# The final norm beside the last block of the experts, with that block's own 128 rows normed on chip and scattered last

## The chip, the cores and the metric

The kernel runs on one core of a Trainium2 chip. The metric is the device time of one execution in microseconds (us); the median of the runs is compared. The engines are TensorE (PE, with its weight loads PEld), VectorE (DVE), ScalarE (ACT), GpSimd (POOL) and SyncE (SP), which here only issues DMAs. A `q` behind a name (SPq, POOLq) is that engine's queue of instructions.

## The reference

One step of a decoder layer over 1024 prompt rows and 64 sample rows of width 1024, all in float32. Behind the attention and the convolution come a mixture of experts and a last norm:

```python
def rmsnorm(x, g):
    xf = x.astype(jnp.float32)
    y = xf * lax.rsqrt(jnp.mean(xf * xf, axis=-1, keepdims=True) + RMS_EPS)
    return (y * g.astype(jnp.float32)).astype(x.dtype)
...
    hid = jax.nn.silu(jnp.einsum('nd,edf->nef', x, w_gate)) * jnp.einsum('nd,edf->nef', x, w_up)
    hid = hid * combine[..., None].astype(hid.dtype)
    y = jnp.einsum('nef,efd->nd', hid, w_down)
...
        yp = yp + hier_moe(rmsnorm(yp, norm_ffn[l]), ...)
        ys = ys + hier_moe(rmsnorm(ys, norm_ffn[l]), ...)
...
    y_prompt = rmsnorm(yp, norm_final)
    y_sample = rmsnorm(ys, norm_final)
```

Each row goes to two of 16 experts (`combine` is zero elsewhere). `y_prompt` and `y_sample` are the two outputs that this change touches.

## The kernel before

The program has four stages with a barrier between them: `project_in`, `attend`, `mix_out`, `experts`. `mix_out` leaves two tables in device memory: `x1_rows` (the rows before the mixture, to which the experts' results are added; the trace calls it x_rows) and `h_rows` (the normed rows, the experts' input). Both have 1088 rows and 128 spare ones. It then sorts the rows by expert into blocks of 128 slots. `ends[e]` is the first block of expert e (a small table of integers that each engine reads into registers), `slot_ids[:, b]` the row numbers of block b (empty slots point at spare rows), `slot_w[:, b]` the weights of its rows.

`experts` runs over the blocks, every expert with one or more. In a block:

- POOL copies the row numbers and gathers the rows of a coming block from `h_rows` by an indirect DMA into `landing` (L1915, L1918).
- DVE copies them to `rows` (L2002), PE turns them (L2057), ACT and DVE split them in a high and a low part (L1949, L2007).
- PE multiplies with the gate weights, then the up weights (L2065 to L2069), ACT and DVE form `hid` (L1961, L2020), PE turns it (L2090) and multiplies with the down weights into two PSUM tiles `y` (L2100 to L2105). The semaphore `downed` counts finished blocks.
- ACT and DVE each scale one half of `y` by `slot_w` into the tile `y_out` (L1977, L2034), once the scatter before has read it (`y_stored`), and POOL adds `y_out` to the rows of `x1_rows` by an accumulating indirect DMA (L1935).
- In the first block of an expert ACT and DVE also split the weights of the expert to come (`split_hi` L1783, `split_rest` L1788), and SP has its weights loaded into one of two sets of buffers (half 0 and half 1).

The scaling of `y` stands at the end of `block_step` on ACT and DVE. A loop (`expert_loops`) calls `block_step`; ahead of each expert's first block two registers are read from `ends`.

Behind the blocks stands the final norm. SP waits for all the scatters, then loads nine tiles of `x1_rows` (eight of 128 rows and one of 64) into the weight buffers of half 0, which the last expert doesn't use. ACT squares and sums each tile (L1990) and takes the root (L1993), DVE inverts it (L2048) and scales the tile (L2050), SP stores the tile to the output:

```python
            total = sp.value_load(ends[0:1, NE:NE + 1], min_val=NE, max_val=MAXB)
            sp.wait_ge(y_stored, 16 * total)
            for t in range(TT):
                n = tokens(t)
                sp.dma_start(x1[t][0:n, :], io["x1"][P * t:P * t + n, :]).then_inc(x_loaded[t], 16)
            for t in range(TT):
                sp.wait_ge(scaled, t + 1)
                sp.dma_start(io["y"][t], x1[t][0:tokens(t), :]).then_inc(out_stored, 16)
            sp.wait_ge(out_stored, 16 * TT)
```

With the inputs of this case there are 24 blocks; the last expert has one of them.

Of the kernel before, what the change touches and what calls it, by code (L numbers as in the profile page):

```python
# [22 lines left out]
I32 = mybir.dt.int32  # L23
U32 = mybir.dt.uint32
BF16 = mybir.dt.bfloat16
ALU = mybir.AluOpType
# [44 lines left out]
def tokens(t):  # L71
    return P if t < QT_N else NB * NT
# [1252 lines left out]
def mix_out(nc, io, keep):  # L1325
# [5 lines left out]
    with ExitStack() as stack:  # L1331
# [43 lines left out]
        ends_f = p.sb("ends_f", [P, NE + 1])  # L1375
# [149 lines left out]
        def _(dve):  # L1525
# [104 lines left out]
            step(nc.vector.tensor_copy(ends_f[:, 1:NE + 1], scan[:, 4, :]))  # L1630
            step(nc.vector.tensor_copy(ends[:, :], ends_f[:, :]))
# [27 lines left out]
            step(nc.vector.tensor_copy(slot_w[:, :], y[0][0][:, MAXB:2 * MAXB]))  # L1659
# [132 lines left out]
def experts(nc, io, keep):  # L1792
# [5 lines left out]
    with ExitStack() as stack:  # L1798
# [50 lines left out]
        stats = p.sb("statsf", [P, TT, 3])  # L1849
        eps = p.sb("epsf", [P, 1])  # L1850
        eps_set = p.sem("eps_setf")
        g_loaded = p.sem("g_loadedf")
        x_loaded = [p.sem(f"x_loadedf{t}") for t in range(TT)]
        out_stored = p.sem("out_storedf")
        squared = p.sem("squaredf")
# [28 lines left out]
        def _(sp):  # L1884
# [14 lines left out]
            total = sp.value_load(ends[0:1, NE:NE + 1], min_val=NE, max_val=MAXB)  # L1899
            sp.wait_ge(y_stored, 16 * total)  # L1900
            for t in range(TT):
                n = tokens(t)
                sp.dma_start(x1[t][0:n, :], io["x1"][P * t:P * t + n, :]).then_inc(x_loaded[t], 16)
# [6 lines left out]
        def _(pool):  # L1910
# [9 lines left out]

            gather(FIRST)
# [16 lines left out]

            block_step(FIRST)
            with pool.Fori(1, total) as b:  # L1940
                block_step(b)
            pool.wait_ge(y_stored, 16 * total)
            pool.wait_ge(gathered, 16 * total + 48)

        @block.scalar
        def _(act):
# [3 lines left out]

            def block_step(b, here=None, following=None):

                if here:
                    if b is not FIRST:
                        act.wait_ge(downed, b)
                    moe.split_hi(act, "down", *here, 0)
                    moe.split_hi(act, "down", *here, 1)
# [16 lines left out]
                act.wait_ge(downed, b + 1)  # L1974
                if b is not FIRST:
                    act.wait_ge(y_stored, 16 * b)
                nc.scalar.activation(y_out[:, 0:512], y[0][:, :], ACT.Copy, scale=slot_w[:, bass.ds(b, 1)]).then_inc(y_act, 1)  # L1977
# [4 lines left out]

            act.wait_ge(eps_set, 1)
            nc.scalar.activation(stats[:, 0, 1:2], eps[:, :], ACT.Sqrt, bias=eps[:, :]).then_inc(rooted, 1)
            for t in range(TT):
                n = tokens(t)
                act.wait_ge(x_loaded[t], 16)
                if t:
                    act.wait_ge(squared, t)
                nc.scalar.activation(squares[0:n, :], x1[t][0:n, :], ACT.Square, accum_out=stats[0:n, t, 0:1]).then_inc(squared, 1)  # L1990
                act.wait_ge(squared, t + 1)
                act.wait_ge(rooted, t + 1)
                nc.scalar.activation(stats[0:n, t, 1:2], stats[0:n, t, 0:1], ACT.Sqrt, bias=eps[0:n, :], scale=1.0 / D).then_inc(rooted, 1)  # L1993

        @block.vector
        def _(dve):
# [12 lines left out]

            def block_step(b, here=None, following=None):  # L2010
                if here:
# [19 lines left out]
                dve.wait_ge(downed, b + 1)  # L2031
                if b is not FIRST:
                    dve.wait_ge(y_stored, 16 * b)
                nc.vector.tensor_scalar(y_out[:, 512:D], y[1][:, :], slot_w[:, bass.ds(b, 1)], None, ALU.mult).then_inc(y_dve, 1)  # L2034
                fetch(b + 2)
# [7 lines left out]

            dve.wait_ge(g_loaded, 16)
            for t in range(TT):
                n = tokens(t)
# [3 lines left out]
                nc.vector.scalar_tensor_tensor(out=x1[t][0:n, :], in0=x1[t][0:n, :], scalar=stats[0:n, t, 2:3], in1=norm_g[0:n, :],  # L2050
                                               op0=ALU.mult, op1=ALU.mult).then_inc(scaled, 1)
# [63 lines left out]
def program(nc, ins, outs, upto=9):  # L2115
# [42 lines left out]
    yp = outs["y_prompt"].rearrange("o (t p) d -> (o t) p d", p=P)  # L2158
    io["y"] = [yp[t] for t in range(QT_N)] + [outs["y_sample"].rearrange("b t d -> (b t) d")]
    io["x1"] = nc.dram_tensor("x1_rows", (TOK + P, D), F32, kind="Internal").ap()  # L2160
    io["h"] = nc.dram_tensor("h_rows", (TOK + P, D), F32, kind="Internal").ap()
    with ExitStack() as stack:
        p = Pools(nc, stack)
        keep = {"ident": p.sb("ident", [P, P]), 
                "ends": p.sb("ends", [P, NE + 1], I32), "slot_ids": p.sb("slot_ids", [P, MAXB + 3], I32),
                "slot_w": p.sb("slot_w", [P, MAXB])}
# [63 lines left out]
```

## Time and profile before

| | |
|---|---|
| median of 3 runs | 1172.65 us (1171.95 to 1175.55) |
| the profiled execution | 1176.73 us, its span 1175.0 us |
| PE busy | 1058.8 us, 90% of the span |
| DVE, ACT, POOL busy | 588.0, 470.9, 137.4 us |
| granted TensorE clock, mean | 0.949 |

The span goes from the first to the last instruction. Times within it are counted from its start. Where several instructions of a kind stand in one row, the row gives the start of the first and their busy time together; "idle before" is the time for which the engine stood still ahead of it, with what ended that.

### The profile page before, as it was taken

Reading aid. Unit: us, or ns where it says so; the run is one execution under the profiler, and the core shown is the slowest. Engines: PE = TensorE matmul, PEld = TensorE weight load, DVE = VectorE, ACT = ScalarE, POOL = GpSimd, SP = SyncE. Lnnn points to the kernel's source line nnn. Section 1 sums busy time; section 2 is a strip of 40 time slices with the busy share of each in tenths; the row PEclk is TensorE's granted clock in tenths of the full one; section 3 lists DMA queues with packets and bytes.
Section 4 is the critical chain, followed back from the end, with each engine's and each line's share of the span. In section 5 each row is a group of like instructions: output and inputs, shape, how many; then the busy total and the mean of one; then the engine's idle time right before and its main releaser. Section 6 shows DMA issues by size and latency. Waiting matters only on the chain. (4 is left out here: it accounts for less than half of the span.)

```text
span 1175.0 us, 16330 instructions
## 1 busy us (share of the span) xinstructions
PE 1058.8 (90%) x5923; PEld 861.8 (73%) x5924; DVE 588.0 (50%) x972; ACT 470.9 (40%) x737; POOL 137.4 (12%) x133
## 2 busy tenths in 40 slices
PE   4999999999999998877999549999999999999970
PEld 4789999998566666446888438888888888888760
DVE  4421532010366563325335566665599976559634
ACT  5421101012466652224223224554387755546534
POOL 0000000000100000000000011212134332223220
PEclk8999999999699998998999759999999999999995
DMA  6325121112440008857322563688599976879538
GB/s 208 126 85 208 54 55 54 56 30 76 114 123 2 1 1 271 251 166 231 113 108 99 196 234 88 222 281 269 203 378 395 377 253 230 286 245 394 182 68 325
DMA packets 104161, 207.34 MB, mean 176 GB/s; under 512 B 12648, under 2 KB 47249, under 8 KB 104075
## 3 DMA queue, kind: packets, MB, share of 16 engines
q1 hardware_dynamic: 96764, 179.89, 43.3%
q0 software_dynamic: 7344, 26.74, 8.7%
q8 instruction: 33, 0.54, 0.2%
q14 instruction: 20, 0.16, 0.0%
HBM read 175.75 MB, written 36.55 MB: 181 GB/s over the span
## 5 line engine op out<-in xcount | busy, mean ns | idle before, releaser
L602 PE MATMUL bank<-xT_hi,w_hi 128*128 128x384 f32 (+1 forms) x432 | 94.7, 327 | 0.0
L602 PE MATMUL bank<-xT_rest,w_hi 128*128 128x384 f32 (+1 forms) x432 | 93.9, 325 | 0.0
L602 PE MATMUL bank<-xT_hi,w_rest 128*128 128x384 f32 (+1 forms) x432 | 93.9, 325 | 0.0
L1788 DVE TENSOR_TENSOR down_rest<-w_down,down_hi 128x2048 fp32r<-128x2048 f32 x32 | 71.8, 2286 | 19.0 <-ACT down_hi L1783 18.1
L2065 PE MATMUL gate<-gate_hi,rowsT_hi 128*128 128x512 f32 x192 | 77.1, 402 | 0.7 <-ACT rowsT_hi L1949 0.7
L2066 PE MATMUL gate<-gate_rest,rowsT_hi 128*128 128x512 f32 x192 | 77.8, 405 | 0.0
L2100 PE MATMUL y<-down_hi,hidT_hi 128*128 128x512 f32 x192 | 76.9, 401 | 0.0
L2066 PE MATMUL up<-up_rest,rowsT_hi 128*128 128x512 f32 x192 | 75.7, 394 | 0.0
L1935 POOL DMA_INDIRECT x_rows<-y_out,out_id x24 | 53.2, 2217 | 189.6 <-DVE rows L2002 172.6
L2065 PE MATMUL up<-up_hi,rowsT_hi 128*128 128x512 f32 x192 | 75.2, 392 | 0.0
L2101 PE MATMUL y<-down_rest,hidT_hi 128*128 128x512 f32 x192 | 74.9, 390 | 0.0
L1788 DVE TENSOR_TENSOR gate_rest<-w_gate,gate_hi 128x2048 fp32r<-128x2048 f32 x32 | 73.1, 2283 | 2.5 <-ACT gate_hi L1783 2.5
L602 PEld LDWEIGHTS bank<-xT_hi,w_rest 128*128 128x128 f32 x432 | 73.0, 188 | 0.0
L602 PEld LDWEIGHTS bank<-xT_hi,w_hi 128*128 128x128 f32 x432 | 72.7, 188 | 0.2
L602 PEld LDWEIGHTS bank<-xT_rest,w_hi 128*128 128x128 f32 x432 | 72.3, 188 | 0.0
L1788 DVE TENSOR_TENSOR up_rest<-w_up,up_hi 128x2048 fp32r<-128x2048 f32 x32 | 71.8, 2284 | 0.0
L1783 ACT ACTIVATE down_hi<-w_down 128x2048 fp32r<-128x2048 f32 x32 | 59.8, 1918 | 13.9 <-issue 13.9
L1783 ACT ACTIVATE up_hi<-w_up 128x2048 fp32r<-128x2048 f32 x32 | 61.3, 1919 | 0.1
L1783 ACT ACTIVATE gate_hi<-w_gate 128x2048 fp32r<-128x2048 f32 x32 | 61.0, 1907 | 0.0
L977 ACT ACTIVATE logit<-logit,neg_max 128x256 f32<-128x256 f32 (+7 forms) x80 | 52.2, 656 | 4.8 <-DVE neg_max L1046 4.8
L857 DVE COPY probsT<-turn 128x256 f32<-128x256 f32 (+4 forms) x60 | 28.5, 496 | 49.9 <-PE turn L1183 32.9
L1183 PE MATMUL turn<-ident,logit 128*128 128x128 f32 x276 | 50.8, 301 | 1.6 <-ACT logit L977 1.1
(285 smaller groups left out, 2059.0 us busy)
## 6 DMA issues: line engine op xcount, KB each, us to landing
w_gate<-in_w_gate SPq DMA_DIRECT2D x16, 2048.0 KB, 12.7
w_up<-in_w_up SPq DMA_DIRECT2D x16, 2048.0 KB, 12.8
w_down<-in_w_down SPq DMA_DIRECT2D x16, 2048.0 KB, 14.2
stage<-in_w_in SPq DMA_DIRECT2D x6, 1536.0 KB, 6.8
k_cache<-in_cache_b_k SPq DMA_DIRECT2D x8, 768.0 KB, 9.1
bias_scratch<-bias_one_row SPq DMA_DIRECT2D x1, 5800.0 KB
mixT<-in_x_prompt SPq DMA_DIRECT2D x8, 512.0 KB, 3.9
x<-in_x_prompt SPq DMA_DIRECT2D x8, 512.0 KB, 4.0
```

The lines of the kernel that those rows point to most:

```text
L602: ins = nc.tensor.matmul(bank[3 * (n % 2) + i][:, 0:m], w_tiles(wt, n // CH + 1)[:, k, cols], xt[:, k, c:c + m], start=(k == 0 and x == 0) ...
L857: ins = nc.vector.tensor_copy(out, src)
L977: nc.scalar.activation(logit[:, u % 4, 0:n], logit[:, u % 4, 0:n], ACT.Exp, bias=neg_max[:, u:u + 1], scale=-1.0, accum_out=denom[:, u:u + ...
L1183: ins = nc.tensor.transpose(bank[:, P * x:P * x + P], logit[:, u % 4, P * (k + x):P * (k + x) + P], ident[:, :])
L1783: self.nc.scalar.activation(self.hi[which][half][:, k, :], self.raw[which][half][:, k, :], ACT.Copy).then_inc(self.hi_made, 1)
L1788: self.nc.vector.tensor_tensor(self.rest[which][half][:, k, :], self.raw[which][half][:, k, :], self.hi[which][half][:, k, :].bitcast(F32) ...
L1935: nc.gpsimd.indirect_dma_start(out=io["x1"], out_offset=bass.IndirectOffsetOnAxis(ap=out_id[:, :], axis=0), in_=y_out[:, :], in_offset=Non ...
L2065: nc.tensor.matmul(out[:, :], rowsT_hi[:, k, :], hi[:, k, :], start=(k == 0), stop=False)
L2066: nc.tensor.matmul(out[:, :], rowsT_hi[:, k, :], rest[:, k, :], start=False, stop=False)
L2100: nc.tensor.matmul(y[j][:, :], hidT_hi[:, k, :], moe.hi["down"][half][:, k, cols], start=(k == 0), stop=False)
L2101: nc.tensor.matmul(y[j][:, :], hidT_hi[:, k, :], moe.rest["down"][half][:, k, cols], start=False, stop=False)
```

## The change

The final norm no longer waits for the last block. SP waits only for the scatter of the block before the last, and loads the nine tiles while the last block is worked on. The rows of the last block lack that block's sums at this time; they are normed and stored all the same. Beside this POOL gathers the last block's 128 rows from `x1_rows` into a tile `last_x` on chip. The last block's `y_out` is not scattered to `x1_rows`; DVE adds `last_x` to it, the rows go through the norm as a tenth tile, and when all nine stores are done POOL scatters them over the outputs, once with the row numbers for `y_prompt` and once for `y_sample` (numbers that lie outside an output are dropped; `sample_id` is the row number with the bit of 1024 flipped).

For this the scaling of `y` moves from the end of a block's step to the beginning of the next one's (`store_sums`), on ACT and DVE. They wait there for a new semaphore `y_free`, which POOL raises once the scatter before is done. In the final norm `store_sums` for the last block stands ahead of the fourth tile. The tiles' loads share three semaphores, three tiles to one. `mix_out` makes one more entry of `ends` (one less than the number of blocks) with one more small instruction of DVE.

```diff
+            step(nc.vector.tensor_scalar(ends_f[:, NE + 1:NE + 2], ends_f[:, NE:NE + 1], -1.0, None, ALU.add))
             step(nc.vector.tensor_copy(ends[:, :], ends_f[:, :]))
...
-            total = sp.value_load(ends[0:1, NE:NE + 1], min_val=NE, max_val=MAXB)
-            sp.wait_ge(y_stored, 16 * total)
+            last = sp.value_load(ends[0:1, NE + 1:NE + 2], min_val=NE - 1, max_val=MAXB - 1)
+            sp.wait_ge(y_stored, 16 * last)
...
                 if b is not FIRST:
                     pool.wait_ge(y_stored, 16 * b)
+                    nc.gpsimd.sem_inc(y_free, 1)
...
-            with pool.Fori(1, total) as b:
+            with pool.Fori(1, total - 1) as b:
                 block_step(b)
-            pool.wait_ge(y_stored, 16 * total)
-            pool.wait_ge(gathered, 16 * total + 48)
+            last = pool.value_load(ends[0:1, NE + 1:NE + 2], min_val=NE - 1, max_val=MAXB - 1)
+            pool.wait_ge(y_stored, 16 * last)
+            nc.gpsimd.sem_inc(y_free, 1)
+            nc.gpsimd.tensor_copy(out_id[:, :], slot_ids[:, bass.ds(last, 1)]).then_inc(id_copied, 1)
+            pool.wait_ge(id_copied, last + 1)
+            nc.gpsimd.sem_inc(gather_begun, 1)
+            nc.gpsimd.indirect_dma_start(out=last_x, out_offset=None, in_=io["x1"],
+                                         in_offset=bass.IndirectOffsetOnAxis(ap=out_id[:, :], axis=0)).then_inc(last_gathered, 16)
+            pool.wait_ge(last_number, 1)
+            pool.wait_ge(last_scaled, 1)
+            pool.wait_ge(out_stored, 16 * TT)
+            nc.gpsimd.sem_inc(gather_begun, 1)
+            for rows_of, numbers, n in (("y_prompt", out_id, SEQ), ("y_sample", sample_id, NB * NT)):
+                nc.gpsimd.indirect_dma_start(out=io[rows_of], out_offset=bass.IndirectOffsetOnAxis(ap=numbers[:, :], axis=0),
+                                             in_=y_out[:, :], in_offset=None, bounds_check=n - 1, oob_is_err=False).then_inc(last_stored, 16)
+            pool.wait_ge(last_stored, 32)
+            pool.wait_ge(gathered, 16 * total + 32)
...
+            for t in range(TT):
+                if t == 3:
+                    store_sums(total)
+                act.wait_ge(x_loaded[t // 3], 48)
+                root(t, tokens(t), x1[t][0:tokens(t), :])
+            act.wait_ge(last_added, 1)
+            root(TT, P, y_out[:, :])
...
+            for t in range(TT):
+                if t == 3:
+                    store_sums(total)
+                    dve.wait_ge(y_act, total)
+                    dve.wait_ge(y_dve, total)
+                    dve.wait_ge(last_gathered, 16)
+                    nc.vector.tensor_tensor(y_out[:, :], y_out[:, :], last_x, ALU.add).then_inc(last_added, 1)
+                norm(t, tokens(t), x1[t][0:tokens(t), :]).then_inc(scaled, 1)
+            norm(TT, P, y_out[:, :]).then_inc(last_scaled, 1)
```

The order of the instructions on ACT from the end of the blocks' loop into the final norm, before (here and below TENSOR_LOAD with its ISA rows is the reading of a register from `ends`, and names in brackets are semaphores waited for):

```order
L1948 REGISTER_ALU
L1949 ACTIVATE rowsT_hi<-turn 128x512 [waits turned5]
L1976 REGISTER_ALU [waits downed]
L1977 ISA [waits y_stored]
L1977 ACTIVATE y_out<-y,slot_w 128x512
L1870 REGISTER_ALU
L1870 COMPARE_AND_BRANCH
L1869 UNCONDITIONAL_BRANCH
L1984 ACT_TABLE_LOAD
L1984 ACTIVATE statsf<-epsf 128x1 [waits eps_setf]
L1990 ACTIVATE w_down,statsf<-w_gate 128x1024 [waits x_loadedf0]
L1993 ACTIVATE statsf<-statsf,epsf 128x1 [waits rootedf,squaredf]
```

And the same place now:

```order
L2013 TENSOR_LOAD ends
L2013 ISA x2
L2015 ACT_TABLE_LOAD
L2015 ACTIVATE statsf<-epsf 128x1 [waits eps_setf]
L2020 ACTIVATE w_down,statsf<-w_gate 128x1024 [waits x_loadedf0]
L2023 ACTIVATE statsf<-statsf,epsf 128x1 [waits rootedf,squaredf]
L2020 ACTIVATE w_down,statsf<-w_gate 128x1024 [waits squaredf,x_loadedf0]
L2023 ACTIVATE statsf<-statsf,epsf 128x1 [waits rootedf,squaredf]
L2020 ACTIVATE w_down,statsf<-w_gate 128x1024 [waits squaredf,x_loadedf0]
L2023 ACTIVATE statsf<-statsf,epsf 128x1 [waits rootedf,squaredf]
L1983 ISA [waits y_free,downed]
L1983 ACTIVATE y_out<-y,slot_w 128x512
```

The loading of the function table and three tiles' squares and roots stand ahead of the wait for `downed` and the scaling of the last block's `y`. On DVE three tiles' scaling stands ahead of it in the same way.

The order on ACT from the end of one expert's last block to the first block of the next, before:

```order
L1976 REGISTER_ALU [waits downed]
L1977 ISA [waits y_stored]
L1977 ACTIVATE y_out<-y,slot_w 128x512
L1870 REGISTER_ALU
L1870 COMPARE_AND_BRANCH
L1869 UNCONDITIONAL_BRANCH
L1866 TENSOR_LOAD ends
L1866 ISA x2
L1867 TENSOR_LOAD ends
L1867 ISA x2
L1783 ACTIVATE down_hi<-w_down 128x2048 [waits down_loaded1,downed]
```

And now:

```order
L1881 REGISTER_ALU
L1881 COMPARE_AND_BRANCH
L1880 UNCONDITIONAL_BRANCH
L1877 TENSOR_LOAD ends
L1877 ISA x2
L1878 TENSOR_LOAD ends
L1878 ISA x2
L1983 ISA [waits y_free,downed]
L1983 ACTIVATE y_out<-y,slot_w 128x512
L1784 ACTIVATE down_hi<-w_down 128x2048 [waits down_loaded1]
```

The branches and the two reads of `ends` now stand ahead of the wait for `downed`; the splitting of the down weights follows the scaling of `y` at once. DVE has the same two changes around its L2034.

The end of POOL's queue, before (the loop's last gather, then only waits):

```order
L1918 DMA landing<-h_rows,row_id 128x1024 [waits gather_id]
L1940 REGISTER_ALU
L1940 COMPARE_AND_BRANCH
L1942 REGISTER_ALU
L1943 REGISTER_ALU [waits y_stored]
L1798 UNCONDITIONAL_BRANCH [waits gathered]
```

And now:

```order
L1929 DMA landing<-h_rows,row_id 128x1024 [waits gather_id]
L1953 ISA
L1953 COMPARE_AND_BRANCH
L1955 TENSOR_LOAD ends
L1955 ISA x2
L1958 ISA [waits y_stored]
L1958 COPY out_id<-slot_ids 128x1
L1961 DMA w_down<-x_rows,out_id 128x1024 [waits id_copied]
L1968 DMA out_y_prompt<-y_out,out_id 1024x1024 [waits out_storedf,last_numberf,last_scaledf]
L1968 DMA out_y_sample<-y_out,sample_id 64x1024
L1971 ISA [waits last_storedf]
L1799 UNCONDITIONAL_BRANCH [waits gathered]
```

One indirect load and two indirect stores stand where there were none; the two stores wait for the nine tiles' stores, and they are the last work of the program.

## Rows read from the trace of the kernel before

**Rows 1.** The page: its head and part 1, engine, busy us, share, instructions.

```profile
span 1175.0 us, 16330 instructions
...
PE 1058.8 (90%) x5923; PEld 861.8 (73%) x5924; DVE 588.0 (50%) x972; ACT 470.9 (40%) x737; POOL 137.4 (12%) x133
```

**Rows 2.** The chain that ended last, its end: start us, us, what.

```profile
1137.02 1.86 PE y L2105 x8
...
1140.76 6.40 DMA x_rows<-y_out,out_id
...
1150.84 11.25 DMA w_up<-x_rows
```

**Rows 3.** Window of 5 us among the stores: PE, PEld, DVE, ACT, POOL, PEclk, DMA, GB/s.

```profile
1165.00:1170.00 5.00, 0.00 (x0) 0.00 (x0) 2.81 (x5) 1.29 (x3) 0.00 (x0) 0.50 1.03 419
```

**Rows 4.** Timeline of POOL around the last two scatters.

```profile
1122.60 1.60 POOL L1935 DMA_INDIRECT x_rows<-y_out,out_id  x1 [8.69 <-DVE rows L2002]
...
1128.78 0.20 POOL L1930 COPY out_id<-slot_ids 128x1 int32 x1 [1.17 <-DMA x_rows<-y_out,out_id]
...
1140.76 1.59 POOL L1935 DMA_INDIRECT x_rows<-y_out,out_id  x1 [11.78 <-DVE rows L2002]
...
1143.34 1.00 POOL L1918 DMA_INDIRECT landing<-h_rows,row_id  x1 [0.79 <-POOL row_id L1915]
```

**Rows 5.** Timeline of ACT, last block and final norm (squares of tiles 0 and 2).

```profile
1133.79 1.08 ACT L1949 ACTIVATE rowsT_hi<-turn 128x512 fp32r<-128x512 f32 x2
...
1139.78 1.28 ACT L1984 ACT_TABLE_LOAD   x1
...
1152.85 1.06 ACT L1990 ACTIVATE w_down<-w_gate 128x1024 f32<-128x1024 f32 x1 [11.48 <-DMA w_gate<-x_rows]
...
1155.60 1.04 ACT L1990 ACTIVATE w_down<-w_gate 128x1024 f32<-128x1024 f32 x1
```

**Rows 6.** Timeline of DVE, last block and final norm (tiles 0 and 1).

```profile
1134.41 1.29 DVE L2007 TENSOR_TENSOR rowsT_lo<-turn,rowsT_hi 128x512 fp32r<-128x512 f32 x2
...
1154.62 1.28 DVE L2050 SCALAR_TENSOR_TENSOR w_gate<-w_gate,statsf,w_down 128x1024 f32<-128x1024 f32 x1
...
1156.02 1.28 DVE L2050 SCALAR_TENSOR_TENSOR w_gate<-w_gate,statsf,w_down 128x1024 f32<-128x1024 f32 x1
```

**Rows 7.** Timeline of SP's queue: the first four loads.

```profile
1147.18 1.77 SPq L1903 DMA_DIRECT2D w_gate<-x_rows  x4
```

**Rows 8.** One line: L1935, its durations in ns and its landings.

```profile
L1935 POOL DMA_INDIRECT x_rows<-y_out,out_id x24: 1582/1597/7755, 724.5 to 1140.8; - x24
...
DMA to landing us min/median/max: 6.0/10.4/14.8
```

**Rows 9.** One line: L1918, its landings.

```profile
DMA to landing us min/median/max: 4.3/8.3/10.1
```

**Rows 10.** DMA issues: x count, KB each, median us from issue to landing.

```profile
h_rows<-hn SPq DMA_DIRECT2D x1, 256.0 KB, 3.0
...
out_y_sample<-w_down SPq DMA_DIRECT2D x1, 256.0 KB, 6.7
```

**Rows 11.** The instructions at a stage's end: POOL, without and with DMAs before; ns.

```profile
L642 POOLq DRAIN  x1: 326/326/326, 308.2 to 308.2; - x1
...
L1798 POOLq DRAIN  x1: 4230/4230/4230, 1149.2 to 1149.2; - x1
...
L1798 SPq COMPARE_BRANCH  x1: 38/38/38, 1174.6 to 1174.6; - x1
```

**Rows 12.** Timelines of ACT and PE where PE is held once.

```profile
1085.20 0.69 ACT L1977 ACTIVATE y_out<-y,slot_w 128x512 f32<-128x512 f32 x1 [3.92 <-DMA x_rows<-y_out,out_id]
...
1086.68 1.93 ACT L1783 ACTIVATE down_hi<-w_down 128x2048 fp32r<-128x2048 f32 x1 [0.78 <-issue]
...
1095.85 0.33 PE L2090 MATMUL hturn<-ident,hid 128*128 128x128 f32 x1 [0.76 <-DVE hid L2020]
```

**Rows 13.** Timeline of DVE in the sorting of the rows.

```profile
675.60 0.17 DVE L1631 CAST ends<-ends_f 128x17 int32<-128x17 f32 x1
```

More of the change, by code:

```diff
@@ L1848, in experts @@
         norm_g, squares = spare[2][:, D:2 * D], spare[2][:, 2 * D:3 * D]
[L1849 removed]
+        last_x = spare[2][:, 3 * D:4 * D]
+        stats = p.sb("statsf", [P, TT + 1, 3])
         eps = p.sb("epsf", [P, 1])
+        sample_id = p.sb("sample_id", [P, 1], I32)
         eps_set = p.sem("eps_setf")
         g_loaded = p.sem("g_loadedf")
[L1853 removed]
+        x_loaded = [p.sem(f"x_loadedf{i}") for i in range(3)]
         out_stored = p.sem("out_storedf")
+        y_free = p.sem("y_free")
+        last_gathered = p.sem("last_gatheredf")
+        last_added = p.sem("last_addedf")
+        last_scaled = p.sem("last_scaledf")
+        last_stored = p.sem("last_storedf")
+        last_number = p.sem("last_numberf")
         squared = p.sem("squaredf")
@@ L1949, in rows_hi, with store_sums @@
                 nc.scalar.activation(rowsT_hi[:, 4 * c:4 * c + 4, :], turn[c][:, :].rearrange("p (k c) -> p k c", k=4), ACT.Copy).then_inc(rowsT_hi_made, 1)
+            def store_sums(ahead):
+                act.wait_ge(downed, ahead)
+                act.wait_ge(y_free, ahead)
+                nc.scalar.activation(y_out[:, 0:512], y[0][:, :], ACT.Copy, scale=slot_w[:, bass.ds(ahead, 1)]).then_inc(y_act, 1)
             def block_step(b, here=None, following=None):
+                if b is not FIRST:
+                    store_sums(b)
                 if here:
-                    if b is not FIRST:
-                        act.wait_ge(downed, b)
                     moe.split_hi(act, "down", *here, 0)
@@ L1981, in _, with root @@
             expert_loops(act, block_step)
+            total = act.value_load(ends[0:1, NE:NE + 1], min_val=NE, max_val=MAXB)
             act.wait_ge(eps_set, 1)
             nc.scalar.activation(stats[:, 0, 1:2], eps[:, :], ACT.Sqrt, bias=eps[:, :]).then_inc(rooted, 1)
-            for t in range(TT):
-                n = tokens(t)
-                act.wait_ge(x_loaded[t], 16)
+            def root(t, n, x):
                 if t:
                     act.wait_ge(squared, t)
-                nc.scalar.activation(squares[0:n, :], x1[t][0:n, :], ACT.Square, accum_out=stats[0:n, t, 0:1]).then_inc(squared, 1)
+                nc.scalar.activation(squares[0:n, :], x, ACT.Square, accum_out=stats[0:n, t, 0:1]).then_inc(squared, 1)
                 act.wait_ge(squared, t + 1)
@@ L2008, in rows_lo, with store_sums @@
                                         hi.bitcast(F32), ALU.subtract).then_inc(rowsT_lo_made, 1)
+            def store_sums(ahead):
+                dve.wait_ge(downed, ahead)
+                dve.wait_ge(y_free, ahead)
+                nc.vector.tensor_scalar(y_out[:, 512:D], y[1][:, :], slot_w[:, bass.ds(ahead, 1)], None, ALU.mult).then_inc(y_dve, 1)
             def block_step(b, here=None, following=None):
+                if b is not FIRST:
+                    store_sums(b)
+                    fetch(b + 1)
                 if here:
@@ L2042, in _, with norm @@
             expert_loops(dve, block_step)
+            total = dve.value_load(ends[0:1, NE:NE + 1], min_val=NE, max_val=MAXB)
+            last = dve.value_load(ends[0:1, NE + 1:NE + 2], min_val=NE - 1, max_val=MAXB - 1)
+            nc.vector.tensor_scalar(sample_id[:, :], slot_ids[:, bass.ds(last, 1)], SEQ, None, ALU.bitwise_xor).then_inc(last_number, 1)
             dve.wait_ge(g_loaded, 16)
-            for t in range(TT):
-                n = tokens(t)
+            def norm(t, n, x):
                 dve.wait_ge(rooted, t + 2)
```

25 lines of the change are left out of this document (9 added, 16 removed).

## Prediction, written before the changed kernel was run

> **What bounds the kernel now.** I read the page first: TensorE is busy for 90% of a span of 1175.0 us [rows 1]. Then the end of the chain of waits, because the change works there. TensorE's last matmuls end at 1137.02 + 1.86 = 1138.9; from there the chain leaves TensorE for good: the scaled sums, the accumulating scatter from 1140.76 for 6.40 us, then the load of a tile for 11.25 us [rows 2]. So 1175.0 - 1138.9 = 36.1 us of the span have no matmul, and this tail is what the change shortens or not. In the middle of the tail and up to its end the DMA engines set the pace: 419 GB/s in a window among the stores [rows 3], while nine tiles of together 4.46 MB (8 x 0.524 and 0.262) come in and go out again. 8.9 MB at 419 GB/s are 21.3 us. The reader should see two things: the loads wait only for the last scatter, and loads and stores share one stretch.
>
> Ahead of the tail the chain stays on TensorE from block to block, 18.2 us each. Only once in the blocks is it held by DVE, for 0.76 us [rows 12]. What the change moves within a block therefore lies beside matmuls.
>
> **The change part by part.** All times are on the span's scale of the old trace, with the last matmul still ending at 1138.9.
>
> *The loads.* The scatter of the block before the last starts at 1122.60, and POOL goes on at 1128.78 [rows 4]. SP then issues its loads at 1128.7 instead of 1147.18. In the old kernel the first square started 5.7 us behind the first load's issue, and that of the third tile 1155.60 - 1147.18 = 8.4 us behind [rows 5, 7]. The third may have landed before, since the squares follow one another without a pause. Three tiles share a semaphore now, so the first group lands between 1134.4 and 1137.1; I take 1137.1, since a gather of 0.5 MB for the coming (empty) block and the new gather of `last_x` run beside them. The whole 5.0 MB need 12 us at 419 GB/s and are in by about 1143, ahead of their use. This is hidden by the last block's matmuls; without that cover it would cost the 18.5 us between 1128.7 and 1147.2.
>
> *ACT.* It ends its rows of the last block at 1134.87. One read of a register and the table load (1.28 us) follow, now beside TensorE; in the old order the table load stood behind the sums, but hidden by the scatter. So ACT is ready by about 1136.9, and starts the squares at 1137.1. A tile's square and root take (1155.60 - 1152.85) / 2 = 1.37 us [rows 5]: three end at 1141.2. **Here is the new wait:** the scaling of the last block's sums stands behind them, though TensorE is done at 1138.9. Sums 0.69 us, then seven squares and roots, over by 1152.
>
> *DVE.* It scales the third tile from 1141.3 to 1142.7, then its half of the sums (0.7), then the new addition of 1024 columns: two of 512 columns take 1.29 us, so 1.3 [rows 6]. `last_x` was asked for at about 1129.8 and at worst lands 10.1 us later [rows 9], which is in time. The addition ends at 1144.7. Six tiles follow at 1156.02 - 1154.62 = 1.40 us each [rows 6] and end at 1153.1, the tenth at 1154.5. DVE sets the pace from here, not the DMAs: 0.524 MB every 1.40 us are 374 GB/s, under the 419 that they reached.
>
> *The last store.* Issued at 1153.1. A store of 256 KB landed after 3.0 us with idle queues, and after 6.7 in the old tail with its backlog [rows 10]. Nearer to idle: 3.9, so 1157.0.
>
> *The scatters.* The wait, 0.8 us of preparation as ahead of the old gather, and the first scatter begins at 1157.8. The second begins behind the first one's 1.6 us on POOL [rows 4], at 1159.4. The trace has no scatter without accumulation. Bounds for its landing: the fastest gather, 4.3 us [rows 9], and the fastest accumulating scatter, 6.0 us, or 14.8 at the worst among weight loads [rows 8]. It moves as a gather does and writes to memory; I take 5.0: 1164.4.
>
> *POOL's end.* This I find only among the instructions at a stage's end. POOL's DRAIN took 0.33 us in a stage in which POOL issued no DMA, but 4.23 us in the last one, behind the indirect DMAs, and it began at 1149.2, when nothing was left on POOL [rows 11]. In the old kernel SP ended 21 us later and hid it. Now POOL ends last, and the 4.23 us are bare: 1168.6, and the 0.4 us between SP's last step at 1174.6 and the span's end [rows 11] make 1169.0. Bounds: 0.3, if the DRAIN was long only because the memory was loaded then, and 4.2.
>
> *Elsewhere.* One more instruction on DVE in the sorting, on the path: 0.17 us and its wait, +0.2 [rows 13]. In a block, branches and reads of `ends` now stand ahead of the wait for `downed`: ACT starts on the down weights 0.8 us sooner. At the one place where TensorE was held, ACT had waited for the scatter and then spent 0.78 us on this [rows 12]; there 0.76 us may come back, -0.7. Against it stands `y_free`: ACT and DVE learn of the scatter through POOL, whose queue has the next gather and its wait for `rows_ready` ahead of it. ACT waited for the scatter in one block of 24, POOL has nothing else there, and it costs some 0.1 us once. Bounds of these together: -0.8 to +0.5.
>
> Sum: 1169.0 + 0.2 - 0.7 = 1168.5, which is 6.5 us under 1175.0. The profiled execution took 1176.73 us and the median is 1172.65, 4.1 lower; I take the difference over to the median: **1166.1 us**.
>
> **A rule weighed.** One scatter kept POOL for 7.755 us where the others took 1.6 [rows 8], beside DVE's splitting of weights. If the gather of `last_x` met the same it would land 6 us later, at 1143 at the soonest and at worst 1146, which would hold the addition (due at 1143.4) by up to 2.6 us; DVE does nothing between 1129 and 1132, so I put no price on it. The Trainium skill says in SBUF — State Buffer, "SBUF: two separate sides", that GpSimd and some VectorE instructions lock each other out of a shared pair of ports, so that descriptors can't be written meanwhile; by this rule too the last scatters, behind all of DVE's work, go undisturbed.
>
> **The rivals.**
>
> *The DRAIN is short in an idle tail.* For it: it ran while nine loads filled the DMA engines. Against: POOL's own DMAs had landed. Then 1169.0 - 3.9 - 0.5 = 1164.6, a time of 1162.2.
>
> *The two scatters run one behind the other at the old price.* 1157.8 + 2 x 6.4 = 1170.6, and with the DRAIN 1175.2, less 0.5: 1174.7, a time of 1172.3, **no change**. Against it: the old gather was issued at 1143.34, before the scatter landed at 1147.16 [rows 2, 4]. A middle way (a landing of 7 to 8 us) gives 1168 to 1169.
>
> *The loads aren't ready.* If the first tiles came 5 us later than taken, everything behind would move by as much: a time of 1171.1. The load of a whole tile took up to 11.25 us [rows 2], but among stores.
>
> *Slower.* The scatters at the end meet what the one of 7.755 us met: 7.8 us on POOL twice and 14.8 to land [rows 8], 1157.8 + 15.5 + 14.8 + 4.6 = 1192.7, a time of 1190. It decides against the change where the last store and the two scatters together take over 17 us from 1157.0 on, the DRAIN not counted, and I find 7.4. Nothing runs beside them.
>
> **How the numbers follow.** Chances: forecast 0.50 (own range 1163.5 to 1169); short DRAIN 0.24; scatters in turn, or the time between, 0.14; loads late 0.06; slower 0.06. A difference under 0.3%, 3.5 us, can't be told from no change; the bound lies at 1169.1. The forecast, the short DRAIN and a third of the scatters' and loads' cases are faster: 0.50 + 0.24 + 0.06 = 0.80; same 0.14; slower 0.06. The range reaches down into the short DRAIN's case (1162.2 less 1) and up to the middle of the cases of late scatters: 1161.2 to 1170.5.
>
> **What would show it.** Loads issued near 1128.7; first square at 1137, ACT's sums at 1141 and not at 1139; the tenth tile scaled by 1154.5; the last plain store landed by 1157; two POOL records for the outputs, the second some 1.6 us behind the first; a DRAIN of about 4 us on POOL as the program's last long row; blocks of 18.2 us as before. I am wrong if DVE or SP, not POOL, ends last, if the scatters' landing is far from 5 us, or if a block grows longer by a wait for `y_free`.

## The result, and the profile after

| | |
|---|---|
| the changed kernel | 1169.80 us, median of 12 runs (1168.13 to 1173.0) |
| the kernel before, same chip | 1174.24 us, median of 12 runs (1170.66 to 1176.94) |
| ratio | 0.9967, 95% interval 0.9952 to 0.9981 |
| the profiled execution | 1169.38 us, its span 1167.6 us |

The change gains 0.33%: 3.9 us by the ratio (2.2 to 5.6), 4.4 us by the medians. The forecast was 6.5. A second timing of the same kernel gave 0.9961 (0.9945 to 0.9977).

The page of the kernel after, its head and part 1. TensorE works as long as before [rows 1], but the span is 7.4 us shorter than that of the one profiled execution of before:

```profile
span 1167.6 us, 16360 instructions
...
PE 1057.3 (91%) x5923; PEld 861.7 (74%) x5924; DVE 590.3 (51%) x976; ACT 470.8 (40%) x740; POOL 147.0 (13%) x133
```

The new tail, in the order of the prediction. First PE's last matmuls, then SP's queue with the nine loads and the last store (timelines of the kernel after; start us, us, what, idle before):

```profile
1138.10 2.01 PE L2158 MATMUL y<-down_hi,hidT_lo 128*128 128x512 f32 x8
```

```profile
1129.84 1.89 SPq L1914 DMA_DIRECT2D w_gate<-x_rows  x4
1131.77 1.99 SPq L1914 DMA_DIRECT2D w_up<-x_rows  x4
1133.80 0.50 SPq L1914 DMA_DIRECT2D w_down<-x_rows  x1
...
1154.47 0.49 SPq L1917 DMA_DIRECT2D out_y_sample<-w_down  x1
```

The loads are issued 10.3 us ahead of the end of the last matmul at 1140.11, not 8.3 us behind it [rows 2, 7]. ACT and DVE in the tail (timelines):

```profile
1138.27 1.06 ACT L2020 ACTIVATE w_down<-w_gate 128x1024 f32<-128x1024 f32 x1 [0.57 <-DMA w_gate<-x_rows]
...
1142.39 0.67 ACT L1983 ACTIVATE y_out<-y,slot_w 128x512 f32<-128x512 f32 x1
```

```profile
1144.04 0.75 DVE L2051 TENSOR_SCALAR y_out<-y,slot_w 128x512 f32<-128x512 f32 x1
1144.87 1.23 DVE L2102 TENSOR_TENSOR y_out<-y_out,w_down 128x1024 f32<-128x1024 f32 x1
...
1153.17 1.27 DVE L2094 SCALAR_TENSOR_TENSOR w_down<-w_down,statsf 64x1024 f32<-64x1024 f32 x1
...
1154.55 1.28 DVE L2094 SCALAR_TENSOR_TENSOR y_out<-y_out,statsf,w_down 128x1024 f32<-128x1024 f32 x1
```

The end of the chain that ended last, with the last store; then the line of the two scatters with its landings, and POOL's and SP's instructions at the stage's end (engine, count, ns, start):

```profile
1154.47 3.31 DMA out_y_sample<-w_down
...
1158.80 1.01 POOL out_y_prompt L1968
1159.81 0.30 issue
1160.11 1.00 POOL out_y_sample L1968
```

```profile
DMA to landing us min/median/max: 2.7/3.0/3.3
```

```profile
L1799 SPq COMPARE_BRANCH  x1: 38/38/38, 1157.8 to 1157.8; - x1
...
L1799 POOLq COMPARE_BRANCH  x1: 43/43/43, 1162.9 to 1162.9; - x1
L1799 POOLq DRAIN  x1: 4317/4317/4317, 1163.1 to 1163.1; - x1
```

SP is done at 1157.8; both scatters have landed at 1162.9; POOL's DRAIN of 4.32 us ends at 1167.4, and the span 0.2 us later. The tail is 1167.6 - 1140.1 = 27.5 us, against 36.1 before and 30.1 forecast. Yet the last matmul ends 1.2 us later than before [rows 2]. So the blocks have lost something that the tail has to pay for. Where: ACT's weight splits, and SP's queue of weight loads, from the first long wait on (timelines of the kernel after):

```profile
924.94 1.92 ACT L1784 ACTIVATE gate_hi<-w_gate 128x2048 fp32r<-128x2048 f32 x1 [1.51 <-DMA w_gate<-in_w_gate]
...
930.36 1.91 ACT L1784 ACTIVATE up_hi<-w_up 128x2048 fp32r<-128x2048 f32 x1 [1.22 <-DMA w_up<-in_w_up]
...
944.60 1.92 ACT L1784 ACTIVATE gate_hi<-w_gate 128x2048 fp32r<-128x2048 f32 x1 [1.70 <-DMA w_gate<-in_w_gate]
...
950.02 1.91 ACT L1784 ACTIVATE up_hi<-w_up 128x2048 fp32r<-128x2048 f32 x1 [1.21 <-DMA w_up<-in_w_up]
```

```profile
911.90 4.54 SPq L1775 DMA_DIRECT2D w_up<-in_w_up  x1
918.97 2.48 SPq L1775 DMA_DIRECT2D w_down<-in_w_down  x1
924.72 0.38 SPq L1775 DMA_DIRECT2D w_gate<-in_w_gate  x1
930.18 5.41 SPq L1775 DMA_DIRECT2D w_up<-in_w_up  x1
```

ACT has to wait for weights at four places, SP needs up to 5.41 us to issue a load of 2 MB that it mostly issues in 0.38, and TensorE is held behind ACT, as here (timeline of PE, kernel after):

```profile
932.58 0.47 PE L2153 MATMUL y<-down_hi,hidT_hi 128*128 128x512 f32 x1 [0.89 <-ACT hidT_hi L2002]
```

And once more one block later:

```profile
952.24 0.47 PE L2153 MATMUL y<-down_hi,hidT_hi 128*128 128x512 f32 x1 [1.27 <-ACT hidT_hi L2002]
```

In the trace of before the same SP rows took 0.37, 0.37, 0.38 and 1.46 us, and ACT waits for no weights there. I call the time from the first matmul of the blocks to the end of the last one the expert stage: 695.9 to 1138.9, 443.0 us, before; 695.4 to 1140.1, 444.7 us, after. The two holds of 0.89 and 1.27 us are more than the difference of 1.7, as before has a hold of its own, of 0.76 us [rows 12].

### The profile page after: what moved, and what is told of

Same layout as the page of the kernel before. It is cut to its first block and busy times, and to the rows that moved or that the text cites. A ratio compares the mean times of both kernels' runs of the same rounds, so it can differ in the third digit from the quotient of the medians.

```text
span 1167.6 us, 16360 instructions
## 1 busy us (share of the span) xinstructions
PE 1057.3 (91%) x5923; PEld 861.7 (74%) x5924; DVE 590.3 (51%) x976; ACT 470.8 (40%) x740; POOL 147.0 (13%) x133
## 5 line engine op out<-in xcount | busy, mean ns | idle before, releaser
L1948 POOL DMA_INDIRECT x_rows<-y_out,out_id x23 | 57.8, 2512 | 172.4 <-DVE rows L2040 157.0
L1789 DVE TENSOR_TENSOR down_rest<-w_down,down_hi 128x2048 fp32r<-128x2048 f32 x32 | 71.8, 2287 | 10.3 <-ACT down_hi L1784 9.4
L2066 DVE TENSOR_TENSOR hid<-up,silu 128x128 f32<-128x128 f32 (+1 forms) x48 | 18.1, 419 | 72.2 <-PE up L2122 72.2
L857 DVE COPY probsT<-turn 128x256 f32<-128x256 f32 (+4 forms) x60 | 28.5, 496 | 48.3 <-PE turn L1183 31.2
## 6 DMA issues: line engine op xcount, KB each, us to landing
w_gate<-in_w_gate SPq DMA_DIRECT2D x16, 2048.0 KB, 13.5
```

The lines of the kernel that those rows point to most:

```text
L857: ins = nc.vector.tensor_copy(out, src)
L1789: self.nc.vector.tensor_tensor(self.rest[which][half][:, k, :], self.raw[which][half][:, k, :], self.hi[which][half][:, k, :].bitcast(F32) ...
L2066: nc.vector.tensor_tensor(hid[:, cols], up[:, cols], silu[:, cols], ALU.mult).then_inc(hid_ready, 1)
```

## The experiments

Each was timed in five rounds beside the kernel before on the same chip. The kernel before had 1174.52 us beside the first four (order_only to after_again), 1173.80 beside the next four (shift_only to before_again) and 1174.12 beside the last four. order_only and tail_only looked for the blocks' loss in the code that the change moves, sp_waits looked at the DRAIN, and after_again repeated the changed kernel.

**order_only.** The sums at the head of the next block and `y_free`, but the old tail (its last two tiles share a semaphore).

```diff
+            def store_sums(ahead):
+                act.wait_ge(downed, ahead)
+                act.wait_ge(y_free, ahead)
...
-            with pool.Fori(1, total - 1) as b:
+            with pool.Fori(1, total) as b:
```

> The scaling of y stands at the beginning of the next block and waits for y_free, as in the change, but the final norm is the old one: it waits for the last block's scatter (the last two tiles share a semaphore). Theory A: the new order and the wait through POOL lengthen the blocks, as in the changed kernel's trace (403.3 us from the first scaling of y to the one before the last, 401.4 before). Then it is 1 to 3 us slower than the kernel before. Theory B: what differed in the blocks is chance between executions; then it is within 1 us of the kernel before, and the end of the program looks as in the old trace, 36 us behind the last matmul.

Measured: 1177.72 us, ratio 1.0021 (1.0003 to 1.0039); expert stage 444.8 us. The loss is there without the new tail. The time is the one that theory A gave, though theory A turned out false.

**tail_only.** The sums stay at the end of a block with the direct wait; only the tail is new.

```diff
-                act.wait_ge(y_free, ahead)
+                if before is not FIRST:
+                    act.wait_ge(y_stored, 16 * before)
```

> The new final norm with the old order in the blocks: y is scaled at the end of a block's step after a direct wait for the scatter, and only the last block's y is scaled in the final norm. It takes for granted that the last expert has one block, as with these inputs. Theory A: the blocks are as before and the whole gain of the tail shows, 6 to 9 us under the kernel before and 2 to 4 under the changed one. Theory B: the order is worth nothing either way, and it takes the changed kernel's time within 1 us, some 4 us under the kernel before.

Measured: 1173.22 us, ratio 0.9979 (0.9960 to 0.9997); tail 28.5 us, expert stage 445.5. Both theories missed this time: it is 2.5 us under before, where A gave 6 to 9 and B some 4. I took it that the loss was there without the new order too, and that the order was therefore cleared. The expert stage is as long, but the trace shows another reason. TensorE is held at 895.06, 932.76 and 1097.41, for 3.2 us together, each time 25 to 26 us behind a scatter that kept POOL for 7.75 us, and never behind a split of late weights. The first of the three (timeline of PE, tail_only):

```profile
895.06 0.33 PE L2143 MATMUL hturn<-ident,hid 128*128 128x128 f32 x1 [1.22 <-DVE hid L2063]
```

So this run doesn't clear the order or `y_free`; that rests on the runs with moved addresses below.

**sp_waits.** SP waits for the two scatters and POOL goes into its DRAIN at once. POOL's wait for its gathers moves ahead of the scatters.

```diff
             sp.wait_ge(out_stored, 16 * TT)
+            sp.wait_ge(last_stored, 32)
...
+            pool.wait_ge(gathered, 16 * total + 32)
             pool.wait_ge(last_number, 1)
...
-            pool.wait_ge(last_stored, 32)
-            pool.wait_ge(gathered, 16 * total + 32)
```

> The changed kernel, but SP waits for the two last scatters instead of POOL, whose queue ends behind their issue. If POOL's DRAIN of 4.3 us is work of its own that starts when the queue gets there, it runs beside the scatters' landing (2.7 us) and the program ends 2 to 3 us earlier than the changed kernel. If the DRAIN waits for the DMAs, or for something that starts with their end, the time stays within 0.7 us.

Measured: 1167.38 us, ratio 0.9937 (0.9917 to 0.9956), tail 25.4 us. POOL's second scatter (timeline), then POOL's and SP's instructions at the end:

```profile
1160.40 1.00 POOL L1970 DMA_INDIRECT out_y_sample<-y_out,sample_id  x1 [0.31 <-issue]
...
L1799 POOLq DRAIN  x1: 6290/6290/6290, 1159.4 to 1159.4; - x1
L1799 SPq COMPARE_BRANCH  x1: 38/38/38, 1163.2 to 1163.2; - x1
```

The DRAIN grows from 4.32 to 6.29 us, but it begins 3.7 us sooner, though the last matmul ends 0.4 us later (1140.5): on the tail's scale it ends at +25.2 instead of +27.3. It begins even before the second scatter's own row on POOL, which ends at 1161.4; from there the DRAIN lasts another 4.3 us, to 1165.7, and in aligned_waits it is the same (scatter's row to 1157.5, DRAIN to 1161.8). So the 6.29 us are the 4.3 of before plus the scatter that POOL still had to work on, and the landings, over at 1163.2, don't lengthen it.

**after_again.** The changed kernel once more.

> The changed kernel once more, on the same chip as the three others. Ratio to the kernel before of 0.995 to 0.998. If the blocks' loss belongs to the change, its trace again shows TensorE held in the single-block experts for 2 to 4 us together; if it is chance, this sum differs from the 2.7 us of the first trace.

Measured: 1169.73 us, ratio 0.9961 (0.9945 to 0.9977); expert stage 444.9 us, tail 27.6. Both figures of the first profile repeat, and so do the two holds for late weights (0.82 and 1.25 us), so that chance is not the cause.

**What all new kernels share.** Not an instruction, but addresses. `ends` and `slot_w` have one column more. A tile is placed on the next multiple of 32 bytes; `ends` has room for it (72 of 96 bytes), `slot_w` goes from 128 to 132 bytes and takes 160. Everything allocated behind it moves by 32 bytes. The first weight tile starts at byte 17440 of a partition instead of 17408 = 68 x 256. The other weight tiles lie a multiple of 256 behind it (those of half 1 a multiple of 16384, the first of half 0 at 84992 = 332 x 256 before the change), so all of them lose their multiple of 256. That became theory C: the moved starts make the weight loads slower. The eight runs below test it.

**shift_only.** The kernel before with one unused column.

```diff
-                "slot_w": p.sb("slot_w", [P, MAXB])}
+                "slot_w": p.sb("slot_w", [P, MAXB + 1])}
```

> The kernel before with one tile widened: slot_w has one more column, unused. The numbers kept in front of the weights then take 416 bytes of a partition instead of 384, and every weight tile starts at 17440 plus a multiple of 16384 bytes (kernel after) instead of 17408, which is a multiple of 256; no instruction is added or moved. Theory C (the shifted start makes the weight loads slower in the stretch where the DMA engines never rest): 2 us slower than the kernel before (+1.0 to +3.5), the loads of the gate landing in 13.4 us at the median instead of 12.7, the expert stage 444.5 to 445.5 us instead of 443.0. Rival B (the profiled execution of before had a lucky expert stage, and nothing in the blocks was lost): no change, within 0.7 us, and an expert stage that varies around the same value as in another execution of the kernel before.

Measured: 1176.48 us, ratio 1.0019 (1.0008 to 1.0030), +2.2 us; expert stage 445.0; the gate's loads land after 13.5 us at the median. SP's queue in this kernel:

```profile
912.32 4.50 SPq L1774 DMA_DIRECT2D w_up<-in_w_up  x1
919.37 2.45 SPq L1774 DMA_DIRECT2D w_down<-in_w_down  x1
925.12 0.38 SPq L1774 DMA_DIRECT2D w_gate<-in_w_gate  x1
930.57 5.38 SPq L1774 DMA_DIRECT2D w_up<-in_w_up  x1
```

One unused column brings back the pattern of the changed kernel's first profile to 0.04 us. That it does so this closely is in part chance, as after_again has 2.6 us at the most in such a row. TensorE is held twice behind late weights, for 0.86 and 1.26 us. Theory C's numbers hold, the rival's don't, and this kernel has neither the new order nor `y_free`.

**aligned.** The changed kernel with the weights at 17408 again.

```diff
+        numbers = p.sb("numbers", [P, NE + 2 + MAXB + 3], I32)
...
-                "ends": p.sb("ends", [P, NE + 2], I32), "slot_ids": p.sb("slot_ids", [P, MAXB + 3], I32),
+                "ends": numbers[:, 0:NE + 2], "slot_ids": numbers[:, NE + 2:],
```

> The changed kernel with ends and slot_ids as two parts of one tile, so that the weight tiles start at 17408 again, as in the kernel before; nothing else is changed. Theory C: 2 us under the changed kernel, so 1167.8 against 1169.8, 6 to 7 us under the kernel before, near the forecast of 6.5 us. Rival A (the in-block order with y_free costs the blocks) and rival B (chance): as the changed kernel, 4 to 4.5 us under before.

Measured: 1166.07 us (6 runs), ratio 0.9937 (0.9916 to 0.9959), so 7.4 us under before; expert stage 442.4, tail 27.6. TensorE, ACT and the DMAs in the stretch from 842 to 960 us, in which single-block experts follow one another. The columns are busy time of PE, PEld, DVE, ACT, POOL, then PEclk, DMA share, GB/s; the kernel after first, then aligned:

```profile
842.00:960.00 118.00, 115.73 (x532) 93.78 (x531) 103.78 (x86) 83.45 (x74) 49.60 (x25) 1.00 1.02 366
```

```profile
842.00:960.00 118.00, 117.89 (x543) 95.67 (x542) 104.95 (x86) 84.10 (x74) 46.05 (x27) 1.00 0.98 362
```

TensorE gets 2.2 us more work done in these 118 us, with the DMA engines less busy. It is held nowhere in the blocks. (The edit also moves four small tiles, `ident`, `ends`, `slot_ids` and `slot_w`; shift_256 and shift_128 below move nothing but what lies behind `slot_w`.)

**aligned_waits.** Both: aligned and sp_waits.

> As the run aligned, and SP waits for the two last scatters while POOL goes into its DRAIN at once. If the two add: 2 us under aligned, so 8 to 9.5 us under the kernel before, a ratio near 0.992. If theory C falls: as the run sp_waits, 7 us under.

Measured: 1164.12 us (4 runs), ratio 0.9916 (0.9897 to 0.9936), 9.9 us under before; expert stage 442.1, tail 25.7. They add. It beats both kernels.

**before_again.** A second profile of the kernel before.

> The kernel before once more, for a second profile of it. Ratio 1.000. Theory C: its expert stage is 443 us again (442.5 to 443.5) and its weights land in 12.7, 12.8 and 14.2 us at the median. Rival B: the expert stage is 444.5 to 445 us, as in the other profiles, and the first profile was an exception.

Measured: 1175.12 us, ratio 1.0007 (0.9994 to 1.0021); expert stage 443.0 us; the weights land after 13.0, 12.7 and 14.0 us. Its tail is 33.9 us, 2.1 less than in the first profile.

**shift_256 and shift_128.** Does the size of the shift count, or that there is one?

```diff
-                "slot_w": p.sb("slot_w", [P, MAXB])}
+                "slot_w": p.sb("slot_w", [P, MAXB + 64])}
```

> The kernel before with slot_w wider by 64 unused columns: every weight tile starts 256 bytes later, at 17664 plus a multiple of 16384, again a multiple of 256. Theory C1 (what counts is the remainder of the start by a power of two up to 256): as the kernel before, within 0.7 us, expert stage 443 us, the gate landing in 13.0 us or less. Rival C2 (what counts is that the tiles moved at all, or the size of slot_w): 2 us slower, expert stage 445 us.

> The kernel before with slot_w wider by 32 unused columns: every weight tile starts 128 bytes later, at 17536 plus a multiple of 16384, a multiple of 128 and not of 256. If the loads need a multiple of 256, 2 us slower, expert stage 445 us, as shift_only. If a multiple of 64 or 128 is enough for them, as the kernel before. The Trainium skill, DMA: Bandwidth & Descriptors, section How a descriptor splits into AXI transactions, says that a transaction starts from a 256-byte boundary, so a start between two costs one more; that would make this run as slow as shift_only.

Measured: by 256 bytes 1174.10 us, ratio 0.9995 (0.9980 to 1.0010), expert stage 443.1; by 128 bytes (`MAXB + 32`) 1177.79 us, ratio 1.0037 (1.0024 to 1.0049), expert stage 445.5. So a move that keeps the multiple of 256 costs nothing, and one by 128 costs as much as or more than one by 32. The queue of the plain DMAs from 690 to 1110 us (packets, MB, share of 16 engines) in shift_256, then in shift_128:

```profile
q1 hardware_dynamic: 36512, 88.08, 55.1%
```

```profile
q1 hardware_dynamic: 36512, 88.08, 56.6%
```

The same packets and bytes occupy the DMA engines 2.7% longer. The trace of before has 55.1% here, aligned 55.2%, the changed kernel 56.4%. The Trainium skill, DMA: Bandwidth & Descriptors, section How a descriptor splits into AXI transactions, says that a transaction must start from a 256-byte-aligned address; in its table a descriptor of 576 bytes that starts between two such addresses takes one transaction more than one that starts on them. The two shifts agree with it in where the border lies. They don't in size: a packet holds 2.4 KB here on average (88.08 MB / 36512), so one more transaction would be about a tenth, an estimate by that page, and 2.7% was measured.

**order_aligned and tail_aligned.** The first two experiments again, without the shift (the same edit as in aligned).

> The run order_only (sums at the head of the next block, the semaphore y_free, the old end) with the weight tiles at 17408. Theory C: the whole loss of order_only was the shift, so this is as the kernel before, -0.5 us (-1.2 to +0.5), expert stage 442.4 to 443 us. If the order costs something of its own, 0.5 us or more slower than before.

> The run tail_only (the old order in the blocks, the new end) with the weight tiles at 17408; it takes it for granted that the last expert has one block, as these inputs do. Theory C: expert stage 443 us and a tail of 28 us, so 5.5 to 7 us under the kernel before, ratio 0.9945; beside the run aligned (0.9937) it says what the moved sums are worth. If tail_only's longer expert stage (445.5) came from its own code, only 1.5 to 3 us under before, as tail_only.

Measured: order_aligned 1172.25 us, ratio 0.9986 (0.9977 to 0.9996), expert stage 442.5, tail 34.3; tail_aligned 1168.70 us (8 runs), ratio 0.9956 (0.9938 to 0.9973), expert stage 445.1, tail 27.5. For the first I had put the gain at 0.5 us and it is 1.6 (0.5 to 2.7): the new order is not neutral. The second is 5.2 us under before (3.2 to 7.3), at the lower edge of what I expected, and it misses the expert stage: TensorE is held three times in it, for 2.75 us together. By the ratios it gains 2.7 us on tail_only, but the expert stage is only 0.4 us shorter, about the difference of the holds. So in this pair of profiles the cost of the shift is not seen in the expert stage; why is open. One of the three, in tail_aligned, as POOL's scatter, ACT's sums and the hold (timelines of POOL, ACT and PE):

```profile
1070.78 7.75 POOL L1945 DMA_INDIRECT x_rows<-y_out,out_id  x1 [11.91 <-DVE rows L2039]
```

```profile
1085.72 0.69 ACT L1979 ACTIVATE y_out<-y,slot_w 128x512 f32<-128x512 f32 x1 [3.99 <-DMA x_rows<-y_out,out_id]
```

```profile
1096.15 0.33 PE L2143 MATMUL hturn<-ident,hid 128*128 128x128 f32 x1 [0.59 <-DVE hid L2063]
```

A scatter keeps POOL for 7.75 us instead of 1.6 or 3.35, lands late, ACT waits 3.99 us for it, and TensorE's next held matmul begins 25.4 us behind the scatter. The other two (scatters at 868.5 and 906.0, held matmuls at 894.4 and 931.8) lie 25.9 and 25.8 us apart. The one hold in the first profile of before [rows 12] is of this kind too: its scatter of 7.755 us [rows 8] began at 1070.3, 25.5 us ahead. In order_aligned such a scatter meets the new order (POOL, then ACT):

```profile
1068.14 7.76 POOL L1942 DMA_INDIRECT x_rows<-y_out,out_id  x1 [11.87 <-DVE rows L2016]
```

```profile
1083.14 0.69 ACT L1962 ACTIVATE y_out<-y,slot_w 128x512 f32<-128x512 f32 x1 [4.03 <-POOLq L1936]
1083.72 3.72 ACT L1784 ACTIVATE down_hi<-w_down 128x2048 fp32r<-128x2048 f32 x2
```

ACT waits as long (4.03 us), but goes on to the weights without a pause, where the old order spends another 0.78 us on registers and branches (tail_aligned, and before [rows 12]), and TensorE isn't held. What makes one such scatter long and the next one not wasn't tested.

## Why the prediction was right in the tail and wrong in the size

The forecast in us against the end of the last matmul, and what the kernel after shows:

| step | forecast | measured |
|---|---|---|
| loads issued | -10.2 | -10.3 |
| first square | -1.8 | -1.8 |
| third root done, ACT's sums begin | +2.3 | +2.3 |
| addition of `last_x` done | +5.8 | +6.0 |
| tenth tile scaled | +15.6 | +15.7 |
| last store landed | +18.1 | +17.7 |
| second scatter begins | +20.5 | +20.0 |
| scatters landed | +25.5 | +22.8 |
| POOL's DRAIN done | +29.7 | +27.3 |
| end of the span | +30.1 | +27.5 |

*The loads, ACT, DVE.* Right, within 0.2 us: the loads are hidden by the last block, the sums wait behind three squares and roots, and DVE sets the pace from there. `last_x` landed after 7.5 us, in time.

*The last store.* Taken as 3.9 us between 3.0 and 6.7 [rows 10]; it took 3.3, near the idle end.

*The scatters.* Mis-sized. A landing of 5.0 us was taken from the gathers and the accumulating scatters [rows 8, 9]; they landed after 3.3 and 2.7 us, below both of the bounds that I drew, and the second followed the first after 1.3 us instead of 1.6. Two differences may be why, and no run parts them. The bounds were measured beside weight loads, and nothing loads here. And the two scatters together move only 0.49 MB (288 packets between 1158 and 1164 us): rows that lie outside an output are dropped, so that `y_sample` gets next to nothing, while a gather of the blocks moves 0.52 MB. The bound from below was none. That is 2.2 of the 2.6 us by which the tail is shorter than forecast.

*The DRAIN.* Right: 4.32 us in a tail where no DMA was left, against 4.23 before [rows 11], and 4.3 from POOL's last work in sp_waits too. The two last scatters kept POOL for 1.0 us each, so they met nothing of what makes one long. (The prediction read [rows 8] as one scatter of 7.755 us and all others at 1.6; five more took 3.35 us. Its 1143 for the soonest late landing of `last_x` doesn't follow from its rows either: 1129.8 + 6 + 4.3 is 1140. No term of the sum hung on the two.) The rival of a short DRAIN falls, and the rivals of scatters one behind the other, of late loads and of slow scatters fall with the rows above.

*The old tail.* It was 36.1 us in the one profile that I had, and 33.9 us in before_again; in the five experiments that have the old end it was 34.1 (shift_only), 35.8 (shift_256), 34.7 (shift_128), 34.7 (order_only) and 34.3 (order_aligned). The seven have a mean of 34.8, so 1.3 us of my sum were a long tail of that execution, taken as the kernel's own. I carried the difference of 4.1 us to the median over to the forecast unchanged, which repairs the level but not this difference. The median of three runs, 1172.65, was itself 1.6 us under that of twelve, so the forecast time of 1166.1 stood that much too low; 6.5 us under 1174.24 are 1167.7. Tail against mean tail, the change gains 34.8 - 27.5 = 7.3 us.

*Elsewhere: this step failed.* The prediction put everything outside the tail at -0.8 to +0.5 us and the blocks at 18.2 us as before. The measured expert stage is 1.7 us longer (444.7 against 443.0), and against the 442.4 us that the same code has with its weights in place it is 2.3. Of its parts, the gain of 0.7 us for the moved sums was right in place and about right in size: with the weights at 17408 the expert stage is 442.5 and 442.4 us in order_aligned and aligned, against 443.0 in before, and order_aligned is 0.9986 of before. `y_free` cost nothing that shows. The 0.2 us of the extra instruction in the sorting [rows 13] can't be seen either way: the first matmul of the blocks starts at 695.4 us, and at 695.9 and 694.7 in the two profiles of before. What was missed stands in one line of the diff that I didn't price at all, since it adds no instruction: the wider `slot_w` moves every weight tile off its multiple of 256 bytes. The loads land later, ACT's splits wait for them, and TensorE is held behind ACT for 0.89 + 1.27 = 2.2 us, where aligned has no hold. It costs 2.2 us alone (shift_only, 0.9 to 3.5), and aligned, which is the changed kernel without it, has 0.9937 for 0.9961 to 0.9967.

The parts put together, in us: -7.3 for the tail, -0.6 for the order in the blocks, +2.3 for the shift, which is -5.6 and without the shift -7.9. Measured were -3.9 (-5.6 to -2.2) and -4.6 (-6.5 to -2.7) with the shift, so that the sum lies at the edge of the first interval, and -7.4 (-9.9 to -4.8) without. That the forecast of 6.5 us lies near the last of these is in part luck: a tail taken 1.3 us too long before, and 2.6 us too long after.

## What to carry to other kernels

Read a diff for what it does to addresses too: one more column in a small tile, allocated ahead of large ones, moved all of them by 32 bytes and cost 2.2 us in a stretch where the DMA engines have no slack; where loads bound a stretch, check that the large tiles start on multiples of 256 bytes, and put small tiles of odd size behind them. When an engine that issues indirect DMAs ends last, its DRAIN is in the bill, and letting another engine wait for the last landings lets it begin sooner. Two kernels with an expert stage of the same length can have it for different reasons (tail_only beside the changed kernel): look at what holds TensorE before one is used to clear the other. One profile has one tail: where the forecast is a difference of a few us, a second profile of before is worth as much as the working.

## What the runs showed that I had not expected

- Weight tiles at 32 or 128 bytes beyond a multiple of 256 occupy the DMA engines 56.4 to 56.7% of the stretch from 690 to 1110 us for about the 88.1 MB that take 55.0 to 55.3% at a multiple (seven profiles of each kind), and the gate's loads land after 13.4 to 13.7 us instead of 12.5 to 13.1. The other tiles behind `slot_w` (landing, rows, y_out) moved with the weights in all of these kernels, so their share is not told apart; the waits that hold ACT are for weights.
- In the shifted kernels SP needed 0.38 us to issue most loads of 2 MB, but 2.6 to 5.4 us for the longest of a profile; in the others 1.7 us was the longest. In the changed kernel the first such row (4.54 us at 911.90) stands 13 us ahead of ACT's first split that had to wait for weights.
- The two scatters without accumulation, 0.49 MB together and with nothing beside them, landed after 3.3 and 2.7 us, where the gathers of the blocks took 4.3 at the least [rows 9].
- POOL's DRAIN took 4.32 us when its scatters had landed, and 6.29 when it began right behind the second one's issue, of which 4.3 lie behind that scatter's row on POOL: 2.0 us more for 3.7 us sooner.
- In 11 of the 14 profiles one to five of the accumulating scatters took POOL 7.75 us (none in shift_only, shift_128 and aligned). With the old order nine of eleven such scatters were followed by a hold of TensorE 25 to 26 us later, for 0.6 to 1.3 us by the rows. With the new order, in seven profiles with 20 such scatters, no hold of this kind stands, and in aligned_waits and order_aligned, which have three and one of them, TensorE was never held at all.
